# First loads reordered, pooling products on 144 columns, and the order of splits at the latents' border changed

### What is the reference?

```python
def first_block(x, ...):                       # x: 256 rows x 2048
    for layer in range(DEPTH):
        if layer < N_A_LAYERS:
            hdn = rmsnorm(x, norm_a[i])
            proj = hdn @ w_in_a[i]
            u, gate = proj[..., :E_A], proj[..., E_A:]
            pooled = multiscale_causal_pool(u)  # mean of the last 2, 4, 8 or 16 rows, minus u
            y = jnp.einsum('bsgc,gcd->bsgd', pooled, w_grp_a[i]).reshape(b, s, E_A) * scale_a[i]
            x = x + (y * jax.nn.silu(gate)) @ w_out_a[i]
            ...
        else:                                   # dilated window attention over k_shared, v_shared
            ...
    return rmsnorm(x, norm_f)

def second_block(x, c, ...):
    for i in range(DEPTH):
        if i == N_A_LAYERS_2:                   # the border to the latents
            kv_shift, kv_scale = jnp.split(ada_mod(c, kv_ada_w, kv_ada_b), 2, axis=-1)
            h_kv = rms_norm(x, kv_norm_g) * (1.0 + kv_scale) + kv_shift
            k_nope, k_rope, v = mla_shared_kv(h_kv, ...)   # c_kv, k_r = split(h_kv @ w_dkv)
        shift, scale, gate = jnp.split(ada_mod(c, ada_w[i], ada_b[i]), 3, axis=-1)
        h = rms_norm(x, norm_g[i]) * (1.0 + scale) + shift
        if i < N_A_LAYERS_2:
            out = gmlp_mixer(h, ...)
        else:
            out = mla_mixer(h, k_nope, k_rope, v, ...)     # c_q, z = split(h @ w_in)
        x = x + gate * out
    return x
```

### What was edited?

- First loads: `x` comes in pieces of 256, 256, 512, 512 and 512 columns, the first of them ahead of everything, and the first half unit comes in two quarters issued by ScalarE's queue, with the 16 columns of `vec` that the first scaling needs. The rest of `vec` comes later. The first unit is split by quarters, ahead of the first turned group; units 0 and 1 are split by halves between the turned groups. ScalarE runs one small activation before any data are there. Groups 2 to 7 are turned ahead of odd chunks, no longer of even ones. One unit more is split before the root of the mean square is taken, and the loads of units and modulation weights are reordered to fit.
- Pooling: the first of the two products of each pair has 144 moving columns (128 and a reach of 16) where it had 256.
- Border: the normalized rows are made 512 columns at a time (`more_rows`) between the splits of the first groups, instead of all before them; TensorE waits for each piece instead of for all. The split of `dkv`'s second unit moves behind that of group 1. Of the eight groups of `xa` for `in_q`, one instead of two is modulated and split per `dkv` unit, and groups 4 to 7 beside the units of `in_q`, the last two inside its product.

```diff
@@ -23,6 +23,8 @@
 SCALE_1 = float(HD) ** -0.5
+REACH = P + 16
 SCALE_2 = float(QW) ** -0.5
@@ -54,6 +56,10 @@
 HALF = CPU // 2 * NB
+X_PIECES = ((0, 256), (256, 512), (512, 1024), (1024, 1536), (1536, 2048))
+X_PIECE_OF = (0, 1, 2, 2, 3, 3, 4, 4)
...
@@ -322,11 +329,12 @@
-                sp.dma_start(res[:, :, i * NB:(i + 1) * NB], x.rearrange("(t p) n -> p t n", p=P)[:, :, i * NB:(i + 1) * NB])\
-                    .then_inc(x_in[i], 16)
-            sp.dma_start(tab[:, 0:P], tables[:, 0:P]).then_inc(tab_in, 16)
-            sp.dma_start(vec[:], vectors).then_inc(vec_in, 16)
+                a, b = X_PIECES[i]
+                sp.dma_start(res[:, :, a:b], x.rearrange("(t p) n -> p t n", p=P)[:, :, a:b]).then_inc(x_in[i], 16)
+            load_x(0)
+            sp.dma_start(tab[:, 0:P], tables[:, 0:P]).then_inc(ident_in, 16)
+            load_x(1)
@@ -342,27 +350,32 @@
-            load_x(0)
-            sp.dma_start(raw[0][:, 0:HALF], units[0][:, 0:HALF]).then_inc(first_in, 16)
-            load_x(1)
             sp.dma_start(raw[0][:, HALF:], units[0][:, HALF:]).then_inc(raw_in[0], 16)
...
             load_x(3)
+            sp.dma_start(vec[:, KC:], vectors[:, KC:]).then_inc(vec_in, 16)
+            load_x(4)
             sp.dma_start(tab[:, P:], tables[:, P:]).then_inc(tab_in, 16)
-            for n in range(2, 4):
+            for n in range(2, 6):
                 load_unit(n)
...
             sp.dma_start(pool_tab, pools).then_inc(pool_in, 16)
-            for n in range(4, 6):
-                load_unit(n)
-            for m in range(2, 4):
+            load_unit(6)
+            load_ada(2)
+            load_unit(7)
+            for m in range(3, 5):
                 load_ada(m)
-            with Loop(sp, UNIT0["grp"] // 2 - 1) as j:
+            load_unit(8)
+            for m in range(5, 7):
+                load_ada(m)
+            load_unit(9)
+            load_ada(7)
+            with Loop(sp, UNIT0["grp"] // 2 - 3) as j:
                 for i in range(2):
-                    load_unit(6 + i, 2, j)
-                    load_ada(4 + i, 2, j)
+                    load_unit(10 + i, 2, j)
+                    load_ada(8 + i, 2, j)
             n0, m0 = UNIT0["grp"] + 4, 8 * ADA0["out_a"] + 2
@@ -453,11 +466,13 @@
                     if src is res:
-                        pe.wait_ge(x_in[g // 2], 16)
+                        pe.wait_ge(x_in[X_PIECE_OF[g]], 16)
+                    elif g % 2 == 0:
+                        pe.wait_ge(rows_begun, 2 + g)
                     turn(g0 + g, tiles(src, 2 * P * g))
...
             def product(name, b, X, units_of=4, cols=NB, bs=0, us=0, j=0, first_group=None, chunk0=0, ahead=None,
-                        qs=None, n0=None, then=None, b0=None, split=None, before=None, mid=None, by_tile=False, first=0):
+                        qs=None, n0=None, then=None, b0=None, split=None, before=None, mid=None, by_tile=False, first=0, by_chunk=False, ahead_at=0):
@@ -478,10 +493,13 @@
                         half, at = cc // 2, cc // 2 * HALF + cc % 2 * cols
-                        if cc % 2 == 0 and t == 0:
+                        if by_chunk and c < 2:
+                            if t == 0:
+                                pe.wait_ge(lo_done if c else first_lo_done, 1)
+                        elif cc % 2 == 0 and t == 0:
                             pe.wait_ge(lo_done, 2 * n + half + 1 + 2 * us * j)
                         hi, lo = (w[slot][:, at:at + cols] for w in (w_hi, w_lo))
-                        if ahead is not None and c % 2 == 0 and t == 0:
+                        if ahead is not None and c % 2 == ahead_at and t == 0:
                             turn_ahead(*ahead, c // 2)
@@ -551,20 +569,20 @@
-            pe.wait_ge(tab_in, 16)
-            pe.wait_ge(x_in[0], 16)
+            pe.wait_ge(ident_in, 16)
             for g in range(2):
+                pe.wait_ge(x_in[X_PIECE_OF[g]], 16)
                 turn(TURN0["xa"] + g, tiles(res, 2 * P * g))
...
                 product("in_a", 0, xa, bs=2, us=8, j=j, first_group=TURN0["xa"] if first else None,
-                        ahead=(TURN0["xa"], res) if first else None)
+                        ahead=(TURN0["xa"], res) if first else None, by_chunk=first, ahead_at=1)
                 product("in_a", 1, xa, bs=2, us=8, j=j)
...
                     pe.wait_ge(pool_in, 16)
-                    pe.wait_ge(tab_in, 32)
+                    pe.wait_ge(tab_in, 16)
@@ -573,10 +591,11 @@
                         at = (2 * i + cc) * P
-                        pe.matmul(bank[:, cc * S:(cc + 1) * S], ubuf[:, 0, at:at + P],
-                                  at_(pool_tab, 384 * j, S), start=True, stop=False)
+                        pe.matmul(bank[:, cc * S:cc * S + REACH], ubuf[:, 0, at:at + P],
+                                  at_(pool_tab, 384 * j, REACH), start=True, stop=False, skip_group_check=True)
                         last = pe.matmul(bank[:, cc * S + P:(cc + 1) * S], ubuf[:, 1, at:at + P],
-                                         at_(pool_tab, 384 * j + S, P), start=False, stop=True)
+                                         at_(pool_tab, 384 * j + S, P), start=False, stop=True, skip_group_check=True)
                     last.then_inc(turned, 1)
@@ -775,10 +794,9 @@
             turn_by_tile(TURN0["xq"], side, 0, rows_begun, (1, 2))
-            pe.wait_ge(xn_ready, 1)
             for b in range(2):
                 product("dkv", b, xb, cols=288, first_group=None if b else TURN0["xq"],
-                        ahead=None if b else (TURN0["xq"], side), split=lambda g: 8 + g + 1, first=0 if b else 2)
+                        ahead=None if b else (TURN0["xq"], side), ahead_at=1, split=lambda g: 8 + g + 1, first=0 if b else 2)
@@ -786,14 +804,14 @@
                 if q == 0:
-                    pe.wait_ge(xn_ready, 2)
+                    pe.wait_ge(xn_ready, 1)
                     for i in range(2):
...
                 elif q == 1:
-                    pe.wait_ge(xn_ready, 3)
+                    pe.wait_ge(xn_ready, 2)
                     turn(TURN0["kr"], [(t * P, kr_twice[:, t, :]) for t in range(NT)])
                 elif q == 2:
-                    pe.wait_ge(xn_ready, 4)
+                    pe.wait_ge(xn_ready, 3)
                     for i in range(2):
@@ -1016,8 +1034,9 @@
-                act.wait_ge(raw_in[0] if i else first_in, 16)
-                act.activation(half_of(w_hi, 0, i), half_of(raw, 0, i), ACT.Copy).then_inc(hi_done, 1)
+                act.wait_ge(first_in[i], 16)
+                at = slice(i * NB, (i + 1) * NB)
+                act.activation(w_hi[0][:, at], raw[0][:, at], ACT.Copy).then_inc(hi_done if i else first_hi_done, 1)
@@ -1028,23 +1047,36 @@
-            act.wait_ge(vec_in, 16)
+            act.dma_start(raw[0][:, 0:NB], units[0][:, 0:NB]).then_inc(first_in[0], 16)
+            act.dma_start(vec[:, 0:KC], vectors[:, 0:KC]).then_inc(gain_in, 16)
+            act.dma_start(raw[0][:, NB:HALF], units[0][:, NB:HALF]).then_inc(first_in[1], 16)
+            act.wait_ge(bank_free[0], 1)
+            act.activation(stat[:, 87:88], stat[:, 72:73], ACT.Copy)
             for g in range(8):
-                hi_of(TURN0["xa"] + g, lambda cc: chunk(xa, 2 * g + cc), lambda cc: v("norm_a", 2 * g + cc))
                 if g < 2:
                     first_hi(g)
-                elif g in (3, 5, 7):
-                    split_hi(UNIT0["in_a"] + g // 2)
+                elif g == 2:
+                    act.wait_ge(raw_in[0], 16)
+                    hi_half(0, 1)
+                    hi_half(1, 0)
+                else:
+                    hi_half(g // 2, g % 2)
+                if g == 0:
+                    act.wait_ge(gain_in, 16)
+                hi_of(TURN0["xa"] + g, lambda cc: chunk(xa, 2 * g + cc), lambda cc: v("norm_a", 2 * g + cc))
+            split_hi(UNIT0["in_a"] + 4)
+            act.wait_ge(vec_in, 16)
             act.wait_ge(c_in, 16)
             act.activation(silu_row[:], silu_row[:], ACT.Silu).then_inc(c_ready, 1)
-            split_hi(UNIT0["in_a"] + 4)
+            split_hi(UNIT0["in_a"] + 5)
             for t in range(NT):
                 steps.did(act.activation(side[:, t, :], res[:, t, :], ACT.Square, accum_out=stat[:, t:t + 1]))
-            split_hi(UNIT0["in_a"] + 5)
-            act.wait_ge(tab_in, 32)
+            act.wait_ge(tab_in, 16)
             steps.wait()
             act.activation(stat[:, 2:4], stat[:, 0:2], ACT.Sqrt, scale=1.0 / D, bias=eps).then_inc(rms_ready, 1)
+            split_hi(UNIT0["in_a"] + 6)
@@ -1055,7 +1087,7 @@
                     act.activation(ubuf[:, t, :], ps[t][:], ACT.Copy, scale=stat[:, 4 + t:5 + t]).then_inc(bank_free[par], 1)
-                par, ps = after("in_a", 1, us=8, j=j)
+                par, ps = after("in_a", 1, us=8, j=j, skip=first)
                 for t in range(NT):
@@ -1360,15 +1392,19 @@
                 split_hi(n0 + q)
-                for i in range(2):
```

(72 more changed lines are left out.)

### What does the profiler show before the change?

One profiled execution on the slowest core, in us unless ns is written; L12 is line 12 of the kernel. 1 busy time (PEld: TensorE's weight loads), 2 busy tenths in 40 slices (PEclk: granted clock), 3 DMA queues, 4 the chain that ended last, 5 costly groups with the idle time before them and its releaser, 6 DMA issues.

```text
span 2103.2 us, 28729 instructions
## 1 busy us (share of the span) xinstructions
PE 2074.3 (99%) x9704; PEld 1731.7 (82%) x9704; DVE 1575.2 (75%) x2492; ACT 1091.2 (52%) x1702; POOL 13.7 (1%) x29
## 2 busy tenths in 40 slices
PE   7999999999999999999999999999999999999999
PEld 6888888888888888888788888888888878888887
DVE  5766777878878877777877788777778777666765
ACT  5444454544444444655644454454444447788862
POOL 0000000000000000000000000000000000000000
PEclk9999999999999999999999999999999999999999
DMA  7877678877745445487787887877887775544444
GB/s 284 309 275 274 221 279 306 305 289 277 277 173 190 180 172 202 171 311 276 258 294 287 293 310 279 297 287 284 296 307 270 289 262 177 201 162 159 140 160 160
DMA packets 94544, 522.87 MB, mean 249 GB/s; under 512 B 10417, under 2 KB 10705, under 8 KB 49137
## 3 DMA queue, kind: packets, MB, share of 16 engines
q1 hardware_dynamic: 91520, 506.84, 66.1%
q0 software_dynamic: 2384, 10.57, 1.5%
q10 hardware_dynamic: 544, 4.19, 0.5%
HBM read 517.36 MB, written 4.21 MB: 248 GB/s over the span
## 4 chain that ended last, share of the span: by engine, by line
PE 49%; ACT 1%; DVE 1%; issue 0%; ACTq 0%
PE bank L497 46%; PE bank L519 1%; PE bank L750 1%; PE bank L853 0%; PE bank L855 0%; ACT w_hi L924 0%; PE bank L542 0%; ACT rbuf L1265 0%; PE bank L550 0%; PE bank L551 0%; PE bank L549 0%; ACT silu_row L1463 0%; ACT wide L1351 0%; DVE w_lo L1536 0%; ACT silu_row L1465 0%
## 5 line engine op out<-in xcount | busy, mean ns | idle before, releaser
L924 ACT ACTIVATE w_hi<-raw 128x1024 fp32r<-128x1024 f32 (+2 forms) x702 | 724.1, 1047 | 831.2 <-PE bank L497 559.9
L1536 DVE TENSOR_TENSOR w_lo<-raw,w_hi 128x1024 fp32r<-128x1024 f32 (+2 forms) x702 | 835.2, 1207 | 347.4 <-ACT w_hi L924 344.6
L497 PE MATMUL bank<-w_hi,xa_hi 128*128 128x512 f32 x1952 | 772.7, 396 | 4.2 <-DVE xa_lo L2015 1.9
L497 PE MATMUL bank<-w_hi,xa_lo 128*128 128x512 f32 x1952 | 762.2, 390 | 0.0
L497 PE MATMUL bank<-w_lo,xa_hi 128*128 128x512 f32 x1952 | 761.3, 390 | 0.0
L497 PEld LDWEIGHTS bank<-w_hi,xa_hi 128*128 128x128 f32 x1952 | 367.6, 188 | 80.1 <-issue 4.2
L497 PEld LDWEIGHTS bank<-w_hi,xa_lo 128*128 128x128 f32 x1952 | 367.3, 188 | 77.6
L497 PEld LDWEIGHTS bank<-w_lo,xa_hi 128*128 128x128 f32 x1952 | 367.9, 188 | 74.2
L497 PE MATMUL bank<-w_hi,xb_hi 128*128 128x512 f32 (+2 forms) x864 | 332.5, 385 | 1.4 <-DVE xb_lo L2049 0.6
L497 PE MATMUL bank<-w_hi,xb_lo 128*128 128x512 f32 (+2 forms) x864 | 327.8, 379 | 0.0
L497 PE MATMUL bank<-w_lo,xb_hi 128*128 128x512 f32 (+2 forms) x864 | 327.4, 379 | 0.0
(11 more groups left out here) (256 smaller groups left out, 1226.5 us busy)
## 6 DMA issues: line engine op xcount, KB each, us to landing
raw<-units SPq DMA_DIRECT2D x345, 1024.0 KB, 4.9
ada_raw<-ada_units SPq DMA_DIRECT2D x256, 512.0 KB, 5.5
rows<-ln_rows POOLq DMA_DIRECT2D x8, 512.0 KB, 4.1
raw<-units SPq DMA_DIRECT2D x6, 576.0 KB, 4.2
res<-x SPq DMA_DIRECT2D x4, 512.0 KB, 7.7
held<-res ACTq DMA_DIRECT2D x1, 2048.0 KB, 12.5
rows<-norm_row POOLq DMA_DIRECT2D x2, 1024.0 KB, 6.4
res<-held ACTq DMA_DIRECT2D x1, 2048.0 KB, 11.8
```

What stands on the lines that cost most here:

```text
L497: last = pe.matmul(ps[t][:, 0:cols], l, r, start=c == 0 and k == 0, stop=c == CPU * units_of - 1 and k == 2)
L924: act.activation(half_of(w_hi, n0, i), half_of(raw, n0, i), ACT.Copy).then_inc(hi_done, 1)
L1536: dve.tensor_tensor(half_of(w_lo, n0, i), half_of(raw, n0, i), half_of(w_hi, n0, i), ALU.subtract)\
```

### What were the times without the change?

| what | value |
| --- | --- |
| time, median of 3 executions | 2107.2 us (2104.66 to 2107.67) |
| profiled execution: its own time, its span | 2104.85 us, 2103.2 us |
| TensorE (PE) busy | 2074.3 us, 99% of the span |
| VectorE (DVE), ScalarE (ACT) busy | 1575.2 us, 1091.2 us |
| DMA | 522.87 MB, mean 249 GB/s |
| `res<-x` loads | 4 of 512 KB |
| `vec<-vectors` load, first `tab<-tables` load | 141 KB, 64 KB |

### Faster or slower?

Faster: a run takes 0.55% less time than it did.

The changed kernel takes 2094.98 us (median of 5 executions, 2093.44 to 2096.50) where the kernel before takes 2106.34 us beside it (2104.66 to 2107.67). The ratio is 0.9945 with a 95% interval of 0.9934 to 0.9956, so it is faster by 11.4 us (9.3 to 13.9). The profiled executions have spans of 2103.2 and 2091.7 us, 11.5 us apart.

What follows compares the result with a forecast made beforehand. With TensorE busy 99% of the span, only shortening its stream or waits was taken to help: start 4.3 + pooling 3.0 + border 2.7 = 10.0 us, so 2107.2 - 10.0 = 2097.2 us, between 2092.5 and 2102.0 us.

Steps and rivals of the forecast that it cites:

- the start: Kernel start up to the first unit: chunk 0 at about 8 us from 12.82; 4.3 of 4.8 us stay.
- the border: Around the products dkv and in_q: dkv about 1.5 us earlier, about 1.2 us of the idle before in_q gone; 2.7 us.
- The forecast's lead of 4.8 us: At the start: chunk 0 from 12.82 us to about 8 us, before some is lost again in waits for unit 1.
- Pooling: Pooling products on TensorE: 144 columns for 256 save 0.19 us for each of 16 pairs, 3.0 us.
- The first half: Before dkv: with the second unit's 1.42 us split behind the first group's, dkv begins about 1.5 us earlier.
- The second half: Before in_q: TensorE idles 1.53 us over VectorE's two groups per unit; with one, about 1.2 us goes.
- The feared way to end slower: First product and in_q: load waits and late groups 4 to 7 cost 6 us more than gained, 2113 us; slower 0.02.

### Why was the prediction nearly right in the sum and wrong in one step?

The forecast was 2097.2 us, 10.0 us less than before; measured were 2094.98 us, 11.4 us less (9.3 to 13.9). The main cause of the gain is the start, 5.5 of the 11.4 us by the traces and 4.4 us when timed alone: TensorE's first real matmul comes at 8.92 us in place of 12.82 us, and three stops behind it are gone. With the start's part alone the kernel took 2099.81 us against 2104.49 us, by the ratio 4.4 us less with an interval of 2.5 to 6.5, and its first pooling began at 57.43 us in place of 63.37 us. That the sum came so near is in part luck: the border gave about 1 us less than forecast, and the start, by the traces, about 1 us more.

**The start was forecast at 4.3 us: chunk 0 at 8 us, and half a microsecond lost again to loads of the second unit.** The timing (2.5 to 6.5 us) cannot tell this size from a larger one. Three traces with the old start began pooling at 63.37, 64.60 and 62.08 us, four with the new start at 57.88, 57.43, 57.67 and 58.53 us, means of 63.35 and 57.88 and so 5.5 us. About 0.8 us of that need not be the change's: after the first matmul 8, 11 and 4 matmuls stood 0.43 us apart in the three and 5, 4, 5 and 5 in the four, 0.6 us in the mean, and the trace that began pooling at 64.60 us had once stood still for a late load, 0.2 us in the mean.

The reasons were off more than the size. Chunk 0 came later than forecast (8.92 us), since the second turned group waited 1.25 us for its 256 columns of x. The forecast's lead of 4.8 us also counts the turning of the third group as saved (0.74 us ahead of chunk 0 in the kernel before), which only moved: it takes 0.71 us behind chunk 0 now. And nothing was lost to loads; on the contrary, 1.6 us were won. I had not counted the three distances of 0.75 us (0.23 us is usual) in the first 36 us of the kernel before, where a unit was split whole, and only after a turned group in its middle. All three old-start traces have them and none of the five new-start ones, where halves are split ahead of each group; no run undid that alone.

Of the 5.5 us, then, about 1.6 are these stops, and about 1.6 the place of the third group: with it put back in front, TensorE waited 1.60 us for its data, and chunk 0 came at 11.40 us. That price belongs to the new loads, as in the kernel before this group waited 3.67 us for the split of the first half unit and not for x. The rest, about 2.3 us, holds the 0.8 us above and otherwise the smaller first loads, the split by quarters and the table load together, which no run took apart. The forecast named the 1.28 us load of ScalarE's table among the reasons, which in the kernel before ran at 7.65 us, behind waits for data. Now it runs at 2.32 us. With the extra activation taken out it ran at 2.35 us all the same, so the activation itself is not what moved it.

**Pooling was forecast at 0.19 us for each of 16 pairs, 3.0 us.** This held: 0.65 us became 0.46 us in the trace, and each of the four poolings is 0.75 us shorter (2.54 to 1.79 us). The 144 columns alone gave 3.2 us (1.1 to 5.0) by the ratio, 2.3 us between the medians.

**The border was forecast at 1.5 us ahead of the latents' product `dkv` and 1.2 us of the wait ahead of the queries' product `in_q`.** The first half held and was a little larger: from the first turning of the normalized rows to `dkv` it was 4.97 to 4.98 us in the three traces with the old border and 3.14 to 3.15 us in the five with the new one. But the third group, turned ahead of `dkv` before, now takes 0.7 us inside it. The second half is the step that failed. I said that TensorE idled 1.53 us there because VectorE had two groups of rows to split beside each unit and the next unit was therefore late, and that 1.2 us of it would go with one group per unit. With the groups halved, the wait was 0.78, 1.29, 1.48 and 1.50 us in four traces, against 1.53, 1.08 and 1.36 us with the old border; the mean distance from `dkv` to `in_q` is 32.2 us with the new border and 32.0 us with the old. With the groups left out altogether the wait was still 1.18 us, and ScalarE idled 2.95 us for a load. In the kernel before VectorE indeed had no pause from 1751.45 to 1767.0 us, but taking that work away uncovers a second limit about as long. By the trace the wait is the round trip of two raw buffers: a load may start only when the unit two before it has been split low, and takes about 5 us (5.05 us from the end of the split to the next high split), and both splits of the first half come behind it, while TensorE needs only about 3.2 us for a `dkv` unit of 24 matmuls 0.133 us apart. No run made the round trip shorter or added a buffer, so this cause is read from the trace. From the first turning to `in_q` the means are 37.0 us with the old border and 35.3 us with the new, so the border's part is worth about 1.7 us in place of 2.7, and alone it was within the noise of the timing: ratio 1.000 (0.999 to 1.0009).

For the load, the Trainium skill, page "DMA: Bandwidth & Descriptors", section "Anatomy of one DMA — SWDGE (gpsimd) path", fits a fixed 2.0 us plus the bytes at 436 GB/s, for loads that GpSimd issues; these here are issued by SyncE. By that fit an estimate for a `dkv` unit of 576 KB is 3.4 us and for a unit of 1024 KB 4.4 us. The changed kernel's trace agrees in kind, with a smaller unit little faster than a large one (medians of 4.4 and 4.7 us from issue to landing in this stretch), and both are longer than the fit; the measurement decides.

**The sum.** By the means of the traces it is 5.5 + 3.0 + 1.7 = 10.2 us, which lies in the measured interval of 9.3 to 13.9. The two profiled executions differ by 11.5 us, and most of the rest lies at the border: from the first turning to `in_q` they differ by 2.6 us (36.85 and 34.23) in place of 1.7. There the changed kernel's execution had the shortest wait of all, 0.78 us, and came out of the low clock early: 6 matmuls of `dkv` 0.24 us apart, where the kernel before had 11 and another trace with the new border 16, at 0.11 us each. The three parts alone, timed, sum to 7.6 us by their ratios (7.9 us by their medians), each with an interval of about 2 us either way; that they add up exactly isn't shown. The feared way to end slower, loads starving the first product and late groups holding up `in_q`, did not come: no turned group inside the first product waited, and TensorE's list of waits has none for the late groups.

### What carries over to other kernels?

Look at what stands in front of the first useful matmul in the order of the engine's program, not only at the loads: work that only a later chunk needs, and that waits for a later load, belongs behind the first chunk. Count only the wait as won; the work itself comes back there. In a stream that is 99% busy, list the distances between starts that are longer than usual; three small ones were worth as much as the third group's place. Before less work on an engine is credited with a wait, check whether that engine is itself waiting for a buffer: leaving the work out is a quick test.

### What did the runs show of the hardware?

The moment at which TensorE leaves its low clock differs from run to run for the same code and the same work ahead of it. In `dkv` with the new border, 6 matmuls stood 0.24 us apart in two traces and 16 in three others, about 1.1 us of difference; the profile's granted clock is 0.50 of full speed there (the level of 1.2 GHz) and 1.00 (2.4 GHz) behind, where they stand 0.13 us apart. With the old start, matmuls of 512 columns were 0.43 us apart for about 2.3, 4.0 and 4.8 us after chunk 0 began before the distance fell to 0.23 us: 4, 8 and 11 such distances, up to 1.4 us of difference. For the start the profile shows a granted clock of 1.00 throughout, so that this too is the low clock is concluded from the distances alone. This is part of the noise under all times here, and a difference of one profile's span below some 2 us says little. The Trainium skill, page "TensorE: Matmul & The Clock Gate", section "What's actually happening", has the monitor's window run freely, without a restart at the kernel's begin, and the moment of the rise vary with it by about 500 ns either way. The traces agree that the moment varies, but by 2.5 us between the extremes at the start, and the measurement decides; what makes it vary no run shows.

A load of ScalarE's table can run ahead of the wait of the activation that it serves. Without the extra activation it ran at 2.35 us while that activation waited for data until 4.54 us. In the kernel before, where two waits stand ahead of the first activation in the program, it ran only at 7.65 us, when TensorE's first group had been turned. What decides between the two no run shows.
